# Seven block products in the down projection of a SwiGLU layer

## What was changed

The down product is cut in 2 x 2 x 2 blocks: the rows of the prompt into tiles 0 to 3 and 4 to 7, the features into even and odd slices of 128, the columns of `w_down` into halves of 512. DOWN lists seven products of such blocks, each 11 steps of 128 features by 4 row tiles by one half of 512 columns. S1 to S4 are sums of blocks of activations, made on VectorE in gate/up, one block of features after the next, and stored to `act` beside A11, A12 and A22. `w_down` is loaded once and stays on chip unsplit; the sums T1 to T4 are made of it on VectorE shortly before their use, and each operand is split again for each product. The products of area X (banks 0 to 3) and area Y (banks 4 to 7) are added into the rows of `y` by the lists in EVACS; products 4, 6 and 7 go on in the sum that X holds. The sample's 88 matmuls stand between the steps of the fourth product. For the last four steps of the seventh product the order is by row tile.

```diff
+DOWN = [("A11", "B11", "X"), ("A12", "B21", "Y"), ("S4", "B22", "Y"), ("S2", "T2", "X"), ("S1", "T1", "Y"),
+        ("S3", "T3", "X"), ("A22", "T4", "Y")]
+DOWN[-1] = ("A22", "T4", "X")
+A_NAMES = ["A11", "A12", "A22", "S1", "S2", "S3", "S4"]
+W_BLOCKS = ["B11", "B21", "B22", "B12"]
+FRESH = (0, 1, 2, 4)
+A_RING, B_RING, T_RING = 4, 6, 4
...
+def lo_on_pool(j):
+    kind, x, y = ITEMS[j]
+    return (x >= 5 and y % 2 == 1) if kind == "main" else y == 1
...
+EVACS = {0: [(0, 0, True)], 1: [(0, 0, False)], 2: [(0, 1, True)], 3: [(0, 1, False)],
+         4: [(1, 1, True), (0, 1, False)], 5: [(1, 1, False)]}
...
+            return x.rearrange("p (h n) -> p h n", h=2)[:, :, 0:2 * P]
+
+        def act_block(name):
+            if name == "S3":
+                return prompt(other[:, :])
+            return prompt(of_gated(GATED_OF[{"S1": "A21", "S2": "A11", "S4": "A12"}.get(name, name)]))
+
+        def raw_block(name, k):
+            s, half = (int(name[1]) - 1) * NB + k, int(name[2]) - 1
+            return w_down[:, s, 512 * half:512 * half + 512]
+
+        def w_ready(engine, name, k):
+            g = 3 * W_BLOCKS.index(name) + k // 4
+            engine.wait_ge(d_loaded[g % 3], d_at[g % 3] + 16 * (g // 3 + 1))
+
+        def operand(j):
...
-                s = i % 3
-                if i == 0:
+            def store(b, name):
+                if name == "A11":
+                    sp.wait_ge(c11_done, b + 1)
+                elif name[0] == "A":
+                    sp.wait_ge(times_up, 3 * b + (1 if name == "A22" else 2))
+                else:
+                    sp.wait_ge(summed, 4 * b + ["S3", "S1", "S2", "S4"].index(name) + 1)
+                sp.dma_start(d["act"][A_NAMES.index(name) * NB + b].rearrange("p (c n) -> p c n", c=2),
+                             act_block(name)).then_inc(raw_stored if name[0] == "A" else a_stored, 16)
+
+            def load_w(g):
+                name, k0 = W_BLOCKS[g // 3], g % 3 * 4
+                n, s0, half = min(4, NB - k0), (int(name[1]) - 1) * NB + k0, int(name[2]) - 1
+                sp.wait_ge(product_done, NP - NQ + 1 + ((s0 + n) * 4 * D - 1) // (2 * KH * PART * 4))
+                if g >= 3:
+                    sp.wait_ge(d_loaded[g % 3], d_at[g % 3] + 16 * (g // 3))
+                rows = d["w_down"].rearrange("(k two p) n -> two p k n", two=2, p=P)[int(name[1]) - 1]
+                sp.dma_start(w_down[:, s0:s0 + n, 512 * half:512 * half + 512],
+                             rows[:, k0:k0 + n, 512 * half:512 * half + 512]).then_inc(d_loaded[g % 3], 16)
+
+            def load_a(i):
+                q, k = i // NB, i % NB
+                if i >= A_RING:
+                    sp.wait_ge(pool_lo, LO_A[i - A_RING])
+                else:
...
+            def tile_product(j, i, begin, end):
+                q, k = ITEMS[j][1:]
+                a, b = (q * NB + k) % A_RING, j % B_RING
+                out, rows = pp[:, i + (4 if DOWN[q][2] == "Y" else 0), :], slice(i * P, (i + 1) * P)
+                nc.tensor.matmul(out, a_hi[a][:, rows], b_hi[b][:, :], start=begin, stop=False, skip_group_check=True)
+                nc.tensor.matmul(out, a_hi[a][:, rows], b_lo[b][:, :], start=False, stop=False, skip_group_check=True)
+                return nc.tensor.matmul(out, a_lo[a][:, rows], b_hi[b][:, :], start=False, stop=end, skip_group_check=True)
+
+            def free_bank(q, i):
+                if q == 0:
+                    pe.wait_ge(*[(c11_done, NB), (c11_done, NB), (u3_done, NM), (u3_done, NM)][i])
+                elif q == 1:
+                    pe.wait_ge(*[(c12_done, NM), (c12_done, NM), (c21_done, NM), (c21_done, NM)][i])
+                else:
+                    pe.wait_ge(evacuated, EV_AT[{2: 1, 3: 0, 4: 2, 5: 3, 6: 5}[q], i])
+                    if q == 4 and i < 2:
+                        pe.wait_ge(evacuated, EV_SAMPLE)
+                        pe.wait_ge(lower_copied, 1)
+
+            first_sample = True
+            for j, (kind, x, y_) in enumerate(ITEMS):
+                if kind == "main":
+                    q, k = x, y_
+                    if q == NQ - 1 and k >= NB - LATE:
+                        continue
+                    lower_ready(j)
+                    pe.wait_ge(pool_lo, LO_A[q * NB + k])
+                    for i in (2, 3, 0, 1) if q == 4 else range(4):
+                        if k == 0:
+                            free_bank(q, i)
+                        mm = tile_product(j, i, k == 0 and q in FRESH, k == NB - 1)
+                else:
+                    f, half = x, y_
+                    lower_ready(j)
+                    if first_sample:
+                        pe.wait_ge(dve_lo, PAIR_LO)
+                        pe.wait_ge(evacuated, EV_AT[2, 1])
+                        first_sample = False
+                    nc.tensor.matmul(pp[0:2 * NEW, 4 + half, :], a_pair[:, f, :], b_hi[j % B_RING][:, :], start=f == 0, stop=False,
                                      skip_group_check=True)
...
+            def summing(ins):
+                ins.then_inc(summed, 1)
+                sums[0] += 1
+                dve.wait_ge(summed, sums[0])
+
+            def sums_of(b):
+                dve.wait_ge(times_up, 3 * b + 3)
+                dve.wait_ge(c11_done, b + 1)
+                for name, l, r, op in (("S3", "A11", "A21", ALU.subtract), ("S1", "A21", "A22", ALU.add),
+                                       ("S2", "S1", "A11", ALU.subtract), ("S4", "A12", "S2", ALU.subtract)):
+                    if name == "S2":
+                        dve.wait_ge(raw_stored, 48 * (b + 1))
+                    summing(nc.vector.tensor_tensor(act_block(name), act_block(l) if l != "A21" else prompt(of_gated("C12")),
+                                                    act_block(r) if r != "A21" else prompt(of_gated("C12")), op))
+
...
+            def make(q, k):
+                name = DOWN[q][1]
+                if (q, k) in TEMP and TEMP[q, k] >= T_RING:
+                    q0, k0 = [x for x, n in TEMP.items() if n == TEMP[q, k] - T_RING][0]
+                    j0 = MAIN[q0, k0]
+                    dve.wait_ge(pool_lo if lo_on_pool(j0) else dve_lo, LO_B[j0])
+                elif (q, k) in TEMP:
+                    dve.wait_ge(a_stored, 64 * NB)
+                    dve.wait_ge(s_kept, NB)
+                if name == "T1":
+                    dve.wait_ge(pool_lo, LO_B[LAST_SAMPLE])
+                    dve.wait_ge(dve_lo, LO_B[LAST_SAMPLE - 1])
+                    summing(nc.vector.tensor_tensor(raw_block("B11", k), raw_block("B12", k), raw_block("B11", k), ALU.subtract))
+                    return
+                to = temp[TEMP[q, k] % T_RING][:, :]
+                if name == "T2":
+                    for block in ("B22", "B12", "B11"):
+                        w_ready(dve, block, k)
+                    summing(nc.vector.tensor_tensor(to, raw_block("B22", k), raw_block("B12", k), ALU.subtract))
+                    summing(nc.vector.tensor_tensor(to, to, raw_block("B11", k), ALU.add))
+                elif name == "T3":
+                    summing(nc.vector.tensor_tensor(to, raw_block("B22", k), raw_block("B12", k), ALU.subtract))
+                else:
+                    summing(nc.vector.tensor_tensor(to, raw_block("B21", k), raw_block("B22", k), ALU.subtract))
+                    summing(nc.vector.tensor_tensor(to, to, raw_block("B11", k), ALU.add))
+
+            def evacuate(q):
+                dve.wait_ge(use_done, MAIN[q, NB - 1] + 1)
+                for i in range(4):
+                    for r, half, begin in EVACS[q]:
+                        o = y[:, 4 * r + i, 512 * half:512 * half + 512]
+                        src = pp[:, i + (4 if DOWN[q][2] == "Y" else 0), :]
+                        if begin:
+                            ins = nc.vector.scalar_tensor_tensor(o, o, ALPHA, src, ALU.mult, ALU.add)
+                        else:
+                            ins = nc.vector.tensor_tensor(o, src, o, ALU.add)
+                        ins.then_inc(evacuated, 1)
+
...
+            sums_of(NB - 1)
+            for j, (kind, x, y_) in enumerate(ITEMS):
+                if kind == "main":
+                    ahead = [z for z in ((x, y_ + 1) if y_ + 1 < NB else (x + 1, 0),) if z in T_MADE]
+                    for z in ahead:
+                        if z != (4, 0):
+                            make(*z)
+                if not lo_on_pool(j):
+                    if j < B_RING:
+                        dve.wait_ge(product_done, NP)
+                    lower(dve, nc.vector, j).then_inc(dve_lo, 1)
+                if j == PAIR_AT:
+                    dve.wait_ge(hi_done, PAIR_HI)
                     nc.vector.tensor_tensor(a_pair[:, :, NEW:2 * NEW], a_s[:, :, :], f32(a_pair[:, :, 0:NEW]), ALU.subtract)\
-                        .then_inc(pair_lo, 1)
-            for j in range(NF, NF + 2):
-                lower_a(j)
-            dve.wait_ge(use_done, NF)
```

(138 more changed lines are left out.)

320 lines of the change are left out of this document (112 added, 208 removed).

## The program it belongs to

```python
def post_sublayers(x, mix, ln1_g, ln1_b, w_gate, w_up, w_down, ln2_g, ln2_b):
    h = layer_norm(ALPHA * x + mix, ln1_g, ln1_b)
    f = (jax.nn.silu(h @ w_gate) * (h @ w_up)) @ w_down
    return layer_norm(ALPHA * h + f, ln2_g, ln2_b)
```

## The kernel as it stood

| | |
|---|---|
| time, median of 3 runs | 1535.47 us (1534.58 to 4808.56) |
| time of the profiled execution | 1531.98 us |
| its span | 1530.2 us |
| mean granted clock of TensorE | 0.971 |
| busy: TensorE, VectorE, ScalarE, GpSimd | 1412.0, 827.7, 673.9, 607.0 us |
| down stage, matmuls of 512 columns for the prompt | 3 x 352 = 1,056 |
| down stage, matmuls of 512 columns for the sample | 88 |
| first matmul of the down stage starts at | 1253.5 us |
| idle time of TensorE just before it | 0.4 us |
| from 1518 us to 1530 us, TensorE busy | 1.5 us |

### Its profile

How to read it: one execution, slowest core, us unless ns; L and a number is a source line. 1 busy time by engine, 2 the same in 40 slices (tenths; PEclk the granted TensorE clock), 3 DMA queues, 4 the chain that set the end, 5 groups by cost and what they waited for, 6 DMA issues and landing times.

```text
span 1530.2 us, 23317 instructions
## 1 busy us (share of the span) xinstructions
PE 1412.0 (92%) x8976; PEld 1246.9 (81%) x8976; DVE 827.7 (54%) x1612; ACT 673.9 (44%) x1274; POOL 607.0 (40%) x618
## 2 busy tenths in 40 slices
PE   6999989978988698889949999999999999999997
PEld 5869889976766576668749999999999998876885
DVE  3279999786875688844573333333333333114526
ACT  4367878727765588830053222222222243213120
POOL 3421424540222012133364555556555566412041
PEclk9999999988999899999969999999999999999999
DMA  6101213245774131331101222222222236523341
GB/s 223 46 9 59 63 58 103 66 102 130 189 164 123 59 84 42 97 124 42 59 5 52 84 84 85 84 84 84 71 70 84 84 104 207 171 83 111 117 148 55
DMA packets 99710, 141.99 MB, mean 93 GB/s; under 512 B 18328, under 2 KB 76408, under 8 KB 99600
## 3 DMA queue, kind: packets, MB, share of 16 engines
q1 hardware_dynamic: 99600, 140.51, 30.5%
HBM read 106.28 MB, written 24.23 MB: 85 GB/s over the span
## 4 chain that ended last, share of the span: by engine, by line
PE 51%; DVE 2%; POOL 1%; DMA 1%; issue 1%; ACT 1%; POOLq 0%; DVEq 0%; ACTq 0%
PE ffn L2363 29%; PE ffn L2004 7%; PE ffn L2380 5%; PE ffn L2382 5%; PE ffn L2381 5%; DMA down_raw<-in_w_down 1%; POOL h_T_lo L2562 0%; DVE rows L1946 0%; POOL down_lo L2557 0%; DVE rows L1944 0%; DVE down_lo L2639 0%; POOL w_lo L2535 0%; DVE ln_stats L1921 0%; ACT down_hi L2497 0%; DVE h_T_even L2613 0%
## 5 line engine op out<-in xcount | busy, mean ns | idle before, releaser
L2535 POOL TENSOR_TENSOR w_lo<-w_S,w_hi 128x512 fp32r<-128x512 f32 x88 | 120.3, 1367 | 99.6 <-ACT w_hi L2438 99.6
L2363 PE MATMUL ffn<-h_T_hi,w_hi 128*128 128x264 f32 x704 | 143.5, 285 | 0.0
L2363 PE MATMUL ffn<-h_T_lo,w_hi 128*128 128x264 f32 x704 | 143.1, 285 | 0.0
L2363 PE MATMUL ffn<-h_T_hi,w_lo 128*128 128x264 f32 x704 | 142.3, 283 | 0.0
L2380 PE MATMUL ffn<-down_hi,act_hi 128*128 128x512 f32 x352 | 138.4, 393 | 0.4 <-POOL down_lo L2557 0.4
L2382 PE MATMUL ffn<-down_hi,act_lo 128*128 128x512 f32 x352 | 138.3, 393 | 0.0
L2381 PE MATMUL ffn<-down_lo,act_hi 128*128 128x512 f32 x352 | 138.2, 393 | 0.0
L2438 ACT CAST w_hi<-w_S 128x512 fp32r<-128x512 f32 x88 | 54.7, 622 | 180.8 <-PE ffn L2363 178.9
L2557 POOL TENSOR_TENSOR down_lo<-down_raw,down_hi 128x1024 fp32r<-128x1024 f32 x32 | 80.3, 2515 | 107.8 <-ACT down_hi L2497 79.3
L2632 DVE TENSOR_TENSOR act_lo<-act_raw,act_hi 128x512 fp32r<-128x512 f32 x44 | 37.3, 851 | 147.6 <-ACT act_hi L2505 147.6
L2363 PE MATMUL ffn<-h_B_hi,w_hi 128*128 128x264 f32 x528 | 108.8, 287 | 6.5 <-DVE h_B_lo L2616 6.5
(11 more groups left out here) (359 smaller groups left out, 3932.0 us busy)
## 6 DMA issues: line engine op xcount, KB each, us to landing
down_raw<-in_w_down SPq DMA_DIRECT2D x38, 512.0 KB, 4.1
act<-gated SPq DMA_DIRECT2D x11, 1056.0 KB, 4.1
gate_raw<-in_w_gate SPq DMA_DIRECT2D x11, 1024.0 KB, 5.3
up_raw<-in_w_up SPq DMA_DIRECT2D x11, 1024.0 KB, 5.3
act_raw<-act SPq DMA_DIRECT2D x44, 256.0 KB, 2.8
w_raw<-in_w_in SPq DMA_DIRECT2D x9, 1024.0 KB, 5.5
x_raw<-in_xT SPq DMA_DIRECT2D x8, 528.0 KB, 8.3
key_bias<-scratch_negc SPq DMA_DIRECT2D x8, 512.0 KB, 5.8
```

Source lines behind the costliest of these rows:

```text
L2363: mm = nc.tensor.matmul(pp[:, bank[to] + ch, 0:PIECE], l, x[name][:, k, ch * PIECE:(ch + 1) * PIECE], start=opens and k == 0 and i == 0, s ...
L2535: nc.gpsimd.tensor_tensor(w_lo[n % 2][:, :, :], weight(m, SCHEME[q][0]), f32(w_hi[n % 2][:, :, :]), ALU.subtract).then_inc(w_lo_done, 1)
```

## A guess before measuring

The prediction took TensorE to bound the kernel where the change acts: 1535.5 - 29.7 (products removed) + 9 (border) + 2.5 (areas) + 4 (VectorE) + 1 (gate/up sums) = 1522 us, range 1508 to 1541 us.

## On the chip

Slower: a run takes 2.0% more time than it did.

The kernel after the change takes 1564.29 us (median of 4 runs, 1562.6 to 1565.16) against 1535.03 us before in the same comparison: a ratio of 1.0203 with a 95% interval of 1.0188 to 1.0219. It is slower by 29 us, by about 2% (the interval lies on both sides of 2%), and the forecast was 13 us faster, with a range that ended at 1541 us. The profiled execution has a span of 1561.7 us, 31.5 us more than before.

A forecast was written before the change was run, and what follows sets the result against it.

The forecast's parts named there:

- 132 matmuls fewer: Down stage: 132 of 1,056 block products of 512 columns go, all on TensorE's path, at 0.225 us each: 29.7 us less.
- The border of gate/up and down: Between gate/up and down: the last block's four sums precede VectorE's first lower half, a store queues behind weights: 9 us more.
- Areas of PSUM filled again before the third and the seventh product: Before products 3 and 7: TensorE waits for the first eviction of 0.68 us and its signals: 2.5 us together.
- VectorE from the fourth product on: Down stage, fourth product on: VectorE has about 150 us of work against TensorE's 140 us, partly hidden: 4 us more.
- a ring of buffers: Down stage, fourth product on: a ring of six hides some of VectorE's excess work, leaving 4 us.
- slow rival of 1555 us: Sums slowed beside GpSimd, in gate/up, border, areas and VectorE's later work: 1555 us; no chance of its own given.
- 15 us for VectorE: In the slow case of 1555 us: VectorE's share of the added time, 15 us instead of 4 us.
- late sums in gate/up: In the slow case of 1555 us: sums 2 us late in each of ten blocks, 20 us.
- Sums of activations in gate/up: Gate/up: sums of 0.7 us about fit where u3 waited for TensorE, contended ones don't: 1 us more.

## Looking back

### Why the prediction was wrong

The main cause: in the last four of the seven block products VectorE, held up by GpSimd, sets the pace instead of TensorE. The change gave it 66 sums of weight blocks and most of the lower halves of the weights, which are split anew for each product. Its operations with two operands in SBUF, 0.69 us when alone, are held when they begin within a subtraction of GpSimd, and then take up to 1.8 us. From 1430 to 1530 us VectorE is busy for 98.1 of 100 us. With GpSimd's subtractions (1.55 us each on the mean) replaced by fills that read nothing and leave the lower halves out, the kernel took 1533.2 us instead of 1564.3 when a lower half took GpSimd 1.50 us, and 1536.9 us when it took 1.69 us: the hold of VectorE is worth 27 to 31 us. With the 66 sums left out and the hold in place it took 1530.1 us: 34 us less. Taking away either the load or the hold brings the kernel back to about the 1535 us of before, so it takes both; their shares don't add. Neither brings it to the forecast 1522 us: in the kernel of 1533.2 us TensorE still waited 5.8 us at the border and 8.8 us for GpSimd, and 24 matmuls at about double distance cost 4.8 us.

Point by point:

- **132 matmuls fewer, -29.7 us.** Right in kind and nearly in size: 924 are left, and where nothing holds them up they follow as before (88 in a window of 20 us, against 89). But the distance of 0.225 us, 20 us over 89, was read too small, as such a window counts the matmuls that reach over its edges; over the whole stage before the change it is 0.231 us, and the term is 30.5 us.
- **The border of gate/up and down, +9 us,** by four sums of activations ahead of the first lower half and a store in between. The size was right, 8.3 us more idle time. One part of the reason wasn't, so the size is in part luck: the sums did not wait for a store behind 4 MB of weights. They ran from 1256.98 to 1261.74 us without such a wait, and two of the four took 1.65 us, since GpSimd was making lower halves beside them. With these sums moved behind the first lower halves the kernel gained 4.3 us.
- **Areas of PSUM filled again before the third and the seventh product, +2.5 us.** It was 0.9 us before the third product, but 7.1 us before the seventh, because the evictions came from a VectorE that was behind. With those evictions put first the gap went and the kernel grew by 6 us; with GpSimd reading nothing and all else in place, it was 0.9 us as before the third. The 7.1 us are a symptom.
- **VectorE from the fourth product on, +4 us.** This is the step that failed. The forecast set about 150 us of work against 140 us of TensorE and let a ring of buffers hide most of the rest. From its first sum of weights (1344.4 us) to the end VectorE was busy for 192.0 us, and for 136 us in the kernel whose GpSimd reads nothing: the difference of 56 us is the hold. The 150 us are about what the 123 subtractions and sums in that stretch give at 0.83 us each, the mean of a lower half before the change. That mean was measured while VectorE was busy for 95 of 268 us (1256 to 1524 us), and it hid the two cases. The 40 lower halves of VectorE in the kernel before, 1262 to 1530 us (shortest, median and longest in ns, after the count):

```profile
L2632 DVE TENSOR_TENSOR act_lo<-act_raw,act_hi x40: 682/692/2890, 1264.8 to 1498.1; 128x512 fp32r<-128x512 f32 x40
```

Only three of them began within a subtraction of GpSimd, and took 1.9 to 2.9 us; the other 37 took 0.69 us. Under the new load more than half of the operations began so, and the mean of a lower half was 1.35 us. The gaps behind the border went from 1.6 to 32.7 us. The forecast knew the figures of the held case (1.6 against 0.69 us in gate/up) and used them for its slow rival of 1555 us only, with 15 us for VectorE, which is still too little; that rival is nearer to 1564 us in part by luck, since the 20 us that it has for late sums in gate/up did not come.
- **TensorE's clock.** It had no term in the sum. The repeated gaps brought stretches at 1.2 GHz: 65 matmuls at about double distance, 13.5 us, of which 11 matmuls are behind the gap of the border. With the 66 sums gone, and the gaps down to 10.6 us, it was under 2 us.
- **Sums of activations in gate/up, +1 us.** Nothing measurable: TensorE is fully busy from 840 to 1250 us in both traces.
- **The tail.** It had no term. It grew by 3.1 us; by the timelines, since the last evictions have half as many matmuls of a row tile to hide behind. It is as long with the hold gone, so it is a cost of its own.

The sum of the differences is 8.3 (border) + 1.7 (unchanged code, open) - 30.5 (matmuls) + 31.1 (gaps) + 13.5 (lower clock) + 4.3 (spread) + 3.1 (tail) = 31.5 us of span.

### What to carry to other kernels

When a change moves work to an engine that another one can hold up, don't price it by the mean duration from a stage in which that engine was mostly idle: take the shortest (here 0.69 us) and the held (here 1.7 us) duration from the trace, ask how much of the time the other engine will be reading, and compare the sum with the time that TensorE leaves. One matmul in eight was worth 30 us here, and the operands of the block products cost more than that on the engines that feed it. Where the feeding engine is as busy as TensorE, each of its delays becomes a gap, and a row of gaps costs a second time through the clock.

### What was not expected of the hardware

- The hold between VectorE and GpSimd came with GpSimd's reads and not with its writes. With GpSimd writing the same tiles for 1.5 to 1.7 us each, VectorE's subtractions took 0.69 us; with GpSimd reading two operands, up to 1.79 us. The Trainium skill (SBUF — State Buffer, section Who interferes with whom) states it so, and these runs agree. The statistics of the normalization, with one operand, stayed at 0.68 us in every kernel.
- The engines lose together: GpSimd's subtraction was 1.29 us alone and 1.72 us where it began within a two-operand operation of VectorE.
- A few microseconds of idle time cost more than themselves: after the 7.1 us before the seventh product the first matmuls followed at about double distance, and the window from 1490 to 1510 us has a mean granted clock of 0.76.
